# Splitting the NSA queries and keys on GpSimd and forming their scores in three fp32r passes

**Trace summary.** How to read it: one execution, slowest core, us unless ns; L and a number is a source line. 1 busy time by engine, 2 the same in 40 slices (tenths; PEclk the granted TensorE clock), 3 DMA queues, 4 the chain that set the end, 5 groups by cost and what they waited for, 6 DMA issues and landing times.

```text
span 2795.6 us, 34340 instructions
## 1 busy us (share of the span) xinstructions
PE 2698.4 (97%) x12970; PEld 2127.4 (76%) x12970; DVE 1748.1 (63%) x2576; ACT 1091.2 (39%) x1513; POOL 61.7 (2%) x38
## 2 busy tenths in 40 slices
PE   8999999999999999999999899999999999979996
PEld 6888878656788887888878556888887867667874
DVE  6556665583656556566555574665558645479886
ACT  4122133585312123121133585321215433357775
POOL 0000000000000000000000000000000000012220
PEclk9999999999999999999999999999999999989998
DMA  7222243301332323222243101332223213379996
GB/s 204 90 90 90 76 112 84 62 3 57 106 113 96 103 77 106 90 90 90 86 101 84 40 2 57 122 104 94 101 88 76 86 49 87 119 268 370 372 358 237
DMA packets 245317, 324.40 MB, mean 116 GB/s; under 512 B 68480, under 2 KB 214024, under 8 KB 232800
## 3 DMA queue, kind: packets, MB, share of 16 engines
q1 hardware_dynamic: 237872, 309.83, 34.1%
q0 software_dynamic: 5584, 11.02, 1.5%
q10 hardware_dynamic: 1760, 2.23, 0.2%
HBM read 317.28 MB, written 14.16 MB: 119 GB/s over the span
## 4 chain that ended last, share of the span: by engine, by line
PE 81%; DVE 7%; DMA 3%; DVEq 2%; issue 2%; ACT 2%; SPq 1%; ACTq 0%; POOLq 0%
PE score L948 11%; PE score L949 11%; PE score L950 11%; PE acc L1311 9%; PE acc L1001 8%; PE acc L979 5%; PE acc L981 5%; PE acc L980 5%; PE score L1505 3%; PE acc L1505 2%; DVEq L2258 1%; DMA arena<-in_expert_w_gate 1%; PE acc L1067 1%; PE score L1045 1%; DVE probs L2261 1%
## 5 line engine op out<-in xcount | busy, mean ns | idle before, releaser
L2177 DVE SCALAR_TENSOR_TENSOR x_T<-acc,x_T 128x512 f32<-128x512 f32 x352 | 243.1, 691 | 404.6 <-PE acc L981 404.3
L948 PE MATMUL score<-h_hi,gate_hi 128*128 128x512 f32 x704 | 275.6, 391 | 6.6 <-DVE gate_lo L2082 6.5
L948 PE MATMUL score<-h_hi,up_hi 128*128 128x512 f32 x704 | 275.5, 391 | 0.0
L949 PE MATMUL score<-h_lo,gate_hi 128*128 128x512 f32 x704 | 275.0, 391 | 0.0
L950 PE MATMUL score<-h_hi,gate_lo 128*128 128x512 f32 x704 | 274.9, 390 | 0.0
L950 PE MATMUL score<-h_hi,up_lo 128*128 128x512 f32 x704 | 273.9, 389 | 0.0
L949 PE MATMUL score<-h_lo,up_hi 128*128 128x512 f32 x704 | 273.9, 389 | 0.0
L979 PE MATMUL acc<-hid_hi,down_hi 128*128 128x512 f32 x640 | 250.4, 391 | 2.0 <-DVE x_T L2177 1.7
L981 PE MATMUL acc<-hid_hi,down_lo 128*128 128x512 f32 x640 | 249.1, 389 | 0.0
L980 PE MATMUL acc<-hid_lo,down_hi 128*128 128x512 f32 x640 | 249.1, 389 | 0.0
L1686 ACT ACTIVATE exp_tile<-probs 128x512 f32<-128x512 f32 x88 | 50.8, 625 | 408.0 <-DVE probs L2148 408.0
(11 more groups left out here) (477 smaller groups left out, 5648.0 us busy)
## 6 DMA issues: line engine op xcount, KB each, us to landing
weights<-in_ffn_w_gate SPq DMA_DIRECT2D x44, 1024.0 KB, 5.4
weights<-in_ffn_w_up SPq DMA_DIRECT2D x44, 1024.0 KB, 5.4
weights<-in_ffn_w_down SPq DMA_DIRECT2D x44, 1024.0 KB, 5.6
arena<-in_expert_w_gate SPq DMA_DIRECT2D x32, 1024.0 KB, 6.8
arena<-in_expert_w_up SPq DMA_DIRECT2D x32, 1024.0 KB, 7.7
weights<-in_expert_w_down SPq DMA_DIRECT2D x30, 1024.0 KB, 6.4
weights<-in_w_in SPq DMA_DIRECT2D x23, 1024.0 KB, 5.4
weights<-in_w_out SPq DMA_DIRECT2D x6, 1024.0 KB, 5.1
```

Source lines behind the costliest of these rows:

```text
L948: mm(ps, hi[:, kc, cols], h_hi[:, kc, :], start=kc == 0, stop=False, skip_group_check=True)
L949: mm(ps, hi[:, kc, cols], h_lo[:, kc, :], start=False, stop=False, skip_group_check=True)
L2177: V.scalar_tensor_tensor(x_T[:, c, :], acc[c % 2][:, :], 0.25, x_T[:, c, :], ALU.mult, ALU.add).then_inc(acc_free[c % 2], 1)
```

**Starting point.**

- median of 3 runs: 2799.86 us (2798.66 to 2800.14)
- profiled execution, its own time: 2797.39 us
- its span in the trace: 2795.6 us
- PE busy (TensorE matmuls): 2698.4 us, 97%
- DVE busy (VectorE): 1748.1 us, 63%
- ACT busy (ScalarE): 1091.2 us, 39%
- POOL busy (GpSimd): 61.7 us, 2%
- PE score, line 1045, share of the chain that ended last: 1%
- PE acc, line 1067, share of that chain: 1%
- DVEq, line 2258, share of that chain: 1%

**Task.**

```python
q = rope(q, pos, PARTIAL_ROT)
k_sel = rope(k_sel, pos, PARTIAL_ROT)
k_win = rope(k_win, pos, PARTIAL_ROT)
...
def block(i):      # 128 queries
    ...
    ss = jnp.einsum('bqgrd,bgqnld->bgrqnl', qb, kg).astype(jnp.float32) * scale
    ...
    p_sel = jax.nn.softmax(ss, axis=-1)
    o_sel = jnp.einsum('bgrqnl,bgqnld->bqgrd', p_sel, vg)
    ...
    sw = jnp.einsum('bqgrd,bkgd->bgrqk', qb, kwb).astype(jnp.float32) * scale
    p_win = masked_softmax(sw, wmask)
    o_win = jnp.einsum('bgrqk,bkgd->bqgrd', p_win, vwb)
    o = g[..., 0:1] * o_cmp + g[..., 1:2] * o_sel + g[..., 2:3] * o_win
```

**Patch.** The rotated NSA queries (three tiles of 128x512) and the selected and window keys (one each) are split into a high fp32r part, a rounded copy, and a low part, the rest. GpSimd does this, in two operations a tile, after the first exponential of `attend`; the parts lie in memory that is free at that time. The scores of these two branches are then three fp32r products summed in PSUM (high by high, high by low, low by high), where one f32 product was. The compressed branch and MLA stay in f32. TensorE waits for all five splits before the first such score. VectorE's work is the same as before.

```diff
--- before.py
+++ after.py
@@ -388,6 +388,12 @@
         o_lo = split_at("o_lo", [P, KC, S], "o_T")
         out_hi = [split_at(f"out_hi{j}", [P, 1536], "arena", 3072 + 1536 * j) for j in range(2)]
         out_lo = [split_at(f"out_lo{q}", [P, 1536], "weights", 2048 * q) for q in range(3)]
+        nsa_hi = split_at("nsa_hi", [P, 4, S], "lora")
+        nsa_lo = split_at("nsa_lo", [P, 4, S], "hid")
+        nsa_last = split_at("nsa_last", [P, 2, S], "arena", 15360)
+        NSA_SPLIT = [(nq[:, 0, :], nsa_hi[:, 0, :], nsa_lo[:, 0, :]), (nq[:, 1, :], nsa_hi[:, 1, :], nsa_lo[:, 1, :]),
+                     (nq[:, 2, :], nsa_hi[:, 2, :], nsa_lo[:, 2, :]), (nk[:, 1, :], nsa_hi[:, 3, :], nsa_lo[:, 3, :]),
+                     (nk[:, 2, :], nsa_last[:, 0, :], nsa_last[:, 1, :])]
         LOAD_COLS = [KC * w for w in (256, 224, 256, 256, 256, 256, 128, 256, 256, 256)]
 
         acc = [ctx.enter_context(nc.psum_tensor(f"acc{i}", [P, S], F32)) for i in range(2)]
@@ -442,6 +448,7 @@
         lrstd_ready = sem("lrstd_ready")
         lora_ready = sem("lora_ready")
         rope_ready = sem("rope_ready")
+        nsa_split = sem("nsa_split")
         gate_exp = sem("gate_exp")
         xs_ready = sem("xs_ready")
         rstd_turned = sem("rstd_turned")
@@ -881,7 +888,8 @@
                 w, q, blk = TB * 31, nq[rows, c, :], slice(0, S)
                 k, v = kcmp_T[rows, g, :], [vcmp[:, g, :]]
             else:
-                q, k = nq[rows, c, blk], nk[rows, {"sel": 1, "win": 2}[br], 0:w]
+                q = [t[rows, blk] for t in NSA_SPLIT[c][1:]]
+                k = [t[rows, 0:w] for t in NSA_SPLIT[{"sel": 3, "win": 4}[br]][1:]]
                 vt = vs if br == "sel" else vw
                 v = [vt[:, j, rows] for j in range(i + 1)]
             return dict(q=q, k=k, v=v, w=w, i=i, h=h, br=br, first=first, last=last, out=rows, blk=blk, head=pair,
@@ -1040,9 +1048,16 @@
                                        start=i == 0, stop=i == TB - 1, skip_group_check=True)
                                 if i == TB - 1:
                                     m.then_inc(s_full, 1)
-                    else:
+                    elif pair[0][1]["br"] is None:
                         for n, u in pair:
                             mm(score[n % 4][:, 0:u["w"]], u["q"], u["k"], start=True, stop=True).then_inc(s_full, 1)
+                    else:
+                        pe.wait_ge(nsa_split, at(l, 5, 5))
+                        for j, (x, y) in enumerate(((0, 0), (0, 1), (1, 0))):
+                            for n, u in pair:
+                                m = mm(score[n % 4][:, 0:u["w"]], u["q"][x], u["k"][y], start=j == 0, stop=j == 2)
+                                if j == 2:
+                                    m.then_inc(s_full, 1)
 
                 def turns(n):
                     u = unit_info(n)
@@ -2906,6 +2921,18 @@
             pool.wait_ge(relrow_ready, 1)
             pool.wait_ge(acc_full, mix_full(0, T_LIN))
             pool.dma_start(rel_dram, rrow.unsqueeze(1).broadcast_to([8, P, 384])).then_inc(rel_stored, 16)
+
+            def split_nsa(i):
+
+                full, hi, lo = NSA_SPLIT[i]
+                nc.gpsimd.tensor_copy(hi, full)
+                pool.drain()
+                nc.gpsimd.tensor_tensor(lo, full, hi, ALU.subtract).then_inc(nsa_split, 1)
+
+            for l in range(DEPTH):
+                pool.wait_ge(exp_ready, at(l, NU, 1))
+                for i in range(5):
+                    split_nsa(i)
             pool.wait_ge(rel_stored, 16)
             pool.wait_ge(acc_full, full_at(L, 0, T2["u", 1] + 1))
             pool.dma_start(bias_t, bass.AP(rel_dram.tensor, 127, [[383, P], [384 * P, 8], [1, 256]])
```

**Forecast.** No single engine was taken as the limit where the change acts; the chain of waits lay mostly on VectorE. 2799.9 - 2.6 (fewer passes) + 5 (GpSimd holding up VectorE) = 2802.3 us; predicted 2802, range 2796 to 2811.

**Effect.** Slower: a run takes 0.69% more time than it did.

The changed kernel takes 2816.85 us (median of 5 runs, 2815.11 to 2825.51) where the kernel before takes 2799.86 us. By the medians it is slower by 17.0 us. The ratio over all the runs is put at 1.0069, with a 95% interval of 1.0052 to 1.0087, which is 14.6 to 24.4 us: that it is slower is clear, how much to some 5 us. The profiled execution took 2819.5 us and has a span of 2817.7 us, 22.1 us more than the span before.

A forecast was written before the change was run, and what follows sets the result against it.

The forecast's parts named there:

- TensorE should not wait: Before the first split scores: splits start about 1 us after `attend` (526.1 us), take 7 to 21 us, are needed at 555.3.
- its slow case: GpSimd's splits taking over 28 us, or 128-column passes losing their rate: 2810 us; any slower outcome was given 0.31.
- sharing with VectorE: GpSimd's splits beside VectorE's fast normalisations: 5 us a layer held up, 2.5 after absorption, 5 us added in all.
- ten delays of 0.5 us: Each of ten GpSimd operations a layer holds off one VectorE normalisation by some 0.5 us: 5 us a layer.
- the absorption: VectorE, idle for 6.4 of 26.8 us there, should absorb half of the 5 us a layer, leaving 2.5.
- the sum: Whole kernel: 2799.9 - 2.6 for the passes + 5 for sharing = 2802.3 us.
- The gain of the three passes: Sliding and selected NSA scores: one of four passes removed, 0.42 ns a column saved; 2.6 us on the chain.
- the ceiling: Sliding and selected NSA scores: 12 x 1280 x 0.42 = 6.4 us of TensorE, the most the three passes could gain.
- 2.6 us on the path: NSA score matmuls on the chain of waits: a quarter of 1.7 us goes, six times, 2.6 us.
- the forecast of 2802: Predicted time of the changed kernel, 2802 us, range 2796 to 2811; within 0.2% of before was given 0.60.

**Why the prediction was wrong.**

**The main cause.** The change is 17.0 us slower by the medians (22.1 in the profiled executions) because of how GpSimd's ten small operations a layer are ordered and what they share, not because of TensorE's work. There are two costs. In the first layer, the drain (an instruction with which GpSimd waits until its earlier work is done) between GpSimd's first copy and its first subtraction stood for 33.8 us, until a 1536 KB store that GpSimd had issued just before had landed; TensorE waited 15.1 us for the splits. In the second layer, where no store was in flight, GpSimd held up VectorE's normalisations by 4.4 us, and the MLA part (from the first MLA score to the first score of NSA's compressed branch) grew from 27.0 to 34.1 us. With the drain replaced by a semaphore, and the store still in flight, the kernel took 2810.0 us instead of 2816.9. With the splits alone, the drain's wait removed and the scores left in f32, it took 2813.5 us, 13.7 over the kernel before. With the three passes alone and no split it took 2794.5 us, 4.0 less than the kernel before.

**The step that failed first: TensorE should not wait, since the splits start at 527 us, take 7 to 21 us, and are needed only at 555 us.** The size of the work was right: a copy took 0.61 us and a subtraction 1.26 us, and five pairs with their drains 10.1 us where nothing held them (layer 1). What was left out is what the drain waits for. The diff has a drain right behind a store in the same queue, and the trace of the kernel before shows how long that store takes: 34.8 us to landing. The prediction named a GpSimd that takes over 28 us as its slow case, at 2810 us, without a reason for it; that case came, with 43 us from the first copy to the last subtraction, and cost more. That the drain is the reason is shown from two sides: moving the store behind the splits shrank the gap from 33.15 to 0.24 us, and with the store left in flight for 34.9 us, a semaphore in the drain's place shrank it to 0.1 us. A subtraction done once at the start of the program left the gap at 33.1 us, so it is not the cost of a first use. The Trainium skill, "GPSIMD Engine Reference", section "2.1 Instruction dispatch", states about 6 us for the first call to a freshly loaded kernel. No run here shows such a cost: the first subtraction of the program, where it was put at the start, began 0.24 us after the operation before it, drain included.

**The term that was mis-sized: sharing with VectorE, 5 us for both layers.** The mechanism was right: GpSimd holds up VectorE's fast normalisations. Its price was 5 us a layer, half of it absorbed by VectorE's idle time. In the three kernels where no drain held the splits, the MLA part is 33.3 to 34.9 us in both layers instead of 26.7 and 27.0, so 6.5 to 8.2 us a layer and 13 to 15 in all.

The 5 us a layer before absorption were near the 4.4 measured, but for a reason other than the forecast's ten delays of 0.5 us: six normalisations met a GpSimd operation, and they were held up by 0.1 to 1.05 us each. Here are two of them in layer 1 of the changed kernel, each with the GpSimd subtraction that it met, and one that came when GpSimd was done (start us, us, instruction):

```profile
1591.27 1.26 POOL L2930 TENSOR_TENSOR nsa_lo<-arena,nsa_hi 128x512 fp32r<-128x512 f32 x1
1591.29 1.40 DVE L2279 TENSOR_SCALAR probs<-probs,stats 128x256 f32<-128x256 f32 x1
...
1595.32 1.26 POOL L2930 TENSOR_TENSOR nsa_lo<-arena,nsa_hi 128x512 fp32r<-128x512 f32 x1
1595.48 1.32 DVE L2279 TENSOR_SCALAR probs<-probs,stats 128x384 f32<-128x384 f32 x1
...
1599.26 0.49 DVE L2279 TENSOR_SCALAR probs<-probs,stats 128x512 f32<-128x512 f32 x1
```

The two subtractions end at 1592.53 and 1596.58 us, the two normalisations at 1592.69 and 1596.80, 0.16 and 0.22 us later: a normalisation of 0.35 or 0.42 us ends only after the subtraction that it met.

What failed is the absorption. VectorE was idle for 6.4 us of layer 0's MLA part before the change. But the splits fall at its start, and there the chain of waits ran through VectorE for 7 us already before the change. The chains of layer 1 (start us, us, what), before the change and then after, where VectorE's stretch begins and where TensorE takes over:

```profile
1571.41 0.30 DVE score L2238
...
1578.39 0.55 PE turn L1053 x3
...
1579.52 1.06 PE score L1045 x4
```

```profile
1587.60 0.30 DVE score L2253
...
1598.95 0.90 PE turn L1068 x3
...
1600.90 2.00 PE score L1053 x4
```

VectorE's stretch lasted 6.98 us before and 11.35 after, 4.4 us more, as much as the normalisations grew by: nothing was absorbed. Of VectorE's 6.6 idle us in layer 1 before, 4.3 lay in the last 15.4 us of the part, where TensorE was busy all the time.

The line behind it, for the score of four matmul records, is an echo that was not in the sum at all: a pair of 256-column MLA scores that takes 1.06 us at full clock takes 2.00. TensorE had been idle for almost half of the 8 us before, and its granted clock had fallen to 0.51. The rest of the MLA part, from where TensorE takes over, lasted 22.3 us instead of 19.6, so the echo costs 2.7 us in layer 1. The Trainium skill, "SBUF — State Buffer", section "Who interferes with whom", says that a VectorE instruction in a two-port mode and GpSimd exclude each other for a whole instruction. The traces agree: the fast normalisations of 384 columns grew from 421 to 781 ns and ended just behind GpSimd's subtractions, and the masking beside them stayed at 561 and 559.

**The gain of the three passes was small, as forecast, and smaller than the forecast in the traces.** The forecast was 6.4 us of TensorE's time as the ceiling and 2.6 us on the path. The passes alone took 4.0 us off the median (0.8 to 7.0), but the parts of the trace where they run are only 1.2 us shorter; the interval does not decide between 1.2 and 2.6. The ceiling was too high: three passes at 128 columns were no shorter than four, as the starts of the rows in the kernel after show, a pair of heads and the next operation:

```profile
1626.95 0.44 PE L1058 MATMUL score<-nsa_last,nsa_hi 64*128 64x128 f32 x4
...
1627.42 0.66 PE L1068 MATMUL turn<-const,probs 128*128 128x128 f32 x4
```

From 1626.95 to 1627.42 are 0.47 us. Before, the pair of 128 columns started at 577.75 us and the next operation at 578.18, 0.43 us. At 512 columns it is 0.90 us (1637.89 to 1638.79) after 1.06 (591.96 to 593.02). Over the four widths that is 0.32 us and not 0.53, so 3.8 us for the twelve sets (two branches, three head pairs, two layers).

**How the two costs combine.** They do not add. As long as the drain held GpSimd, its operations ran while VectorE and TensorE stood still anyway, and layer 0 was spared the sharing. So removing TensorE's wait of 15.1 us gave back only 10.5 us in the traces and 6.8 in the medians. In the changed kernel the MLA and NSA parts differ from before by +0.4 and +15.5 us in layer 0 and by +7.1 and -0.6 in layer 1, 22.4 in all, and the two profiled executions differ by 22.1. The medians differ by 17.0: the profiled execution was 2.7 us over the median after, and 2.5 us under it before. Without the drain's wait the time, 2810.0 us, would still have been 8 us over the forecast of 2802, near the upper end of its range.

**What stays open.** How large the loss is to better than some 5 us: the nearly identical kernel with one small subtraction at the start of the program was 23.2 us over the kernel before. Whether the sharing would cost less at another place, for instance in the NSA part or with the low part formed on another engine, was not tried. That the fallen clock follows from the idle TensorE is read from places in the traces where one stands behind the other; no run isolates it.

**What to carry to other kernels.**

Before an engine's queue gets new work, read what is already in flight from that queue: a drain on GpSimd waited for GpSimd's own store too, and a semaphore raised by the instruction that is really needed did not. Work on an idle engine is not free: look for the instructions of the busy engine that it can hold up, count up to the whole length of the new instruction for each that it meets, and look in the chain of waits of just those microseconds, not in the idle time of the whole stage, for whether that is absorbed. And when two costs overlap in time, removing the larger may let the other in.

**What the runs showed of the hardware that was not expected.**

- GpSimd's drain stood until a store that GpSimd had issued had landed: 33.8 us behind a store of 34.8 us. Copies and subtractions linked by a semaphore ran beside the same store without a pause.
- GpSimd on 128x512 f32: 0.61 us for a copy to fp32r and 1.26 us for a subtraction. VectorE took 0.69 us for such a subtraction (the split of the MLA outputs).
- VectorE's normalisation of 256 columns took 0.35 us alone and 1.40 us when it met a GpSimd subtraction of 1.26 us, and ended 0.16 us after it. The masking of 384 columns took 0.56 us in both kernels.
- TensorE's granted clock fell from 1.00 to 0.50 while TensorE stood without work (mean 0.59 over 13.1 us) and stayed there for about 6 us of work. With 4.2 us busy in 8.0 us it fell to 0.51 for the next 5 us. Those are the two levels of 2.4 and 1.2 GHz.
